# A hybrid decoder layer: queries in a stage of their own, sample states inside the chunk loop, softmax division straight from PSUM

## What was changed

The queries of all nine tiles, the samples' first, become a stage ahead of the chunks (18 units of 16 matmuls, with the samples' window attention and their z between them). In chunk c the samples 2c and 2c+1 are worked: ScalarE casts the state and makes a masked copy of B, TensorE takes eight narrow matmuls per sample for y (transposed, 4 columns each) in place of two masked ones of 512 columns, GpSimd scales the state, VectorE adds the update. `act_ov` is gone and VectorE divides out of PSUM; Silu of z of chunk c is taken in chunk c, ahead of the squares of y of chunk c-1. The mask table `selb` and its operand are dropped; buffers are laid out anew, and the second block of the output weights is loaded after the last of the scan. The core of the diff:

```diff
+    def pe_qstage():
+        for u, (i, h) in enumerate(UNITS):
+            pe_q(i, h, 0)
+            pe_q(i, h, 1)
+            if u >= 2:
+                pe_qtr(*UNITS[u - 2])
+            if u == 6:
+                pe_swa_scores()
+            if u == 9:
+                pe_swa_values()
+            if u == 14:
+                pe_swa_tr()
+        pe_qtr(*UNITS[16])
+        pe_qtr(*UNITS[17])
+        pe_z(8, 0, 0)
+        pe_z(8, 0, 1)
+        pe_decr()
+        pe_z(8, 1, 0)
+        pe_z(8, 1, 1)
+        pe.wait_ge(*at('act.z', 1, 8))
+        pe_atr(8, TS)
+    def pe_yo8(s):
...
+        pe.wait_ge(*at('act.sm', 'h0T', s))
...
+        o = bank(B.of[('yoT',)])
+        for j in range(8):
+            m = pe.matmul(o[:, j * 64 + 4 * s:j * 64 + 4 * s + 4], lhsT=h0T[s % 2][:, j * 128:(j + 1) * 128],
+                          rhs=CT[:, j // 4, HALF + 4 * s:HALF + 4 * s + 4], start=True, stop=True)
+        m.then_inc(*sig('pe.sm', 'yoT', s))
+    def pe_sst(s, g):
+        pe.wait_ge(*at('act.sm', 'bms', s))
+        if s == 0:
+            pe.wait_ge(*at('dve.xw', 'o', 8))
+        b = pe_bank(RL, ('sst', s, g), ('dve.sm', 'hn', s, g))
+        pe.matmul(bank(b), lhsT=bms[s % 2][:, g * 128:(g + 1) * 128], rhs=xw8[:, g * 512:(g + 1) * 512], start=True,
+                  stop=True).then_inc(*sig('pe.sm', 'sst', s, g))
...
     def pe_chunks():
...
         for c in range(8):
             pe_scores(c, 0)
             pe_seg(c, 0, 128, Um)
             pe_seg(c, 1, 128, Um)
-            pe_q(c + 1, 0, 0)
+            pe_z(c, 0, 0)
             if c >= 1:
                 pe_atr(c - 1, 128)
             pe_cb(c, 128)
             pe_su(c, 0)
             pe_scores(c, 1)
-            pe_q(c + 1, 0, 1)
+            pe_z(c, 0, 1)
             pe_su(c, 1)
             pe_yoff(c, 0)
             pe_pv(c, 0)
-            pe_q(c + 1, 1, 0)
+            pe_yo8(2 * c)
+            pe_sst(2 * c, 0)
             pe_yoff(c, 1)
             pe_seg(c, 2, 128, Um)
             pe_scores(c, 2)
             pe_pv(c, 1)
-            pe_q(c + 1, 1, 1)
+            pe_z(c, 1, 0)
             pe_seg(c, 3, 128, Um)
-            pe_qtr(c + 1, 0)
+            pe_sst(2 * c, 1)
+            pe_z(c, 1, 1)
             pe_scores(c, 3)
-            pe_z(c, 0, 0)
             pe_pv(c, 2)
+            pe_yo8(2 * c + 1)
+            pe_sst(2 * c + 1, 0)
             pe_ydiag(c, 128, 0)
-            pe_z(c, 0, 1)
+            pe_sst(2 * c + 1, 1)
             pe_ydiag(c, 128, 1)
             if c >= 1:
                 pe_ytr(c - 1, 128)
-            pe_qtr(c + 1, 1)
-            pe_z(c, 1, 0)
             pe_pv(c, 3)
-            pe_z(c, 1, 1)
-    def pe_sample_ssd():
...
+    def pe_sample_y():
...
-        for h in range(2):
-            pe_z(8, h, 0)
-            pe_z(8, h, 1)
+        pe_cb(8, TS)
...
-        pe_ytr(7, 128)
-        pe.wait_ge(*at('dve.sm', 'dtm'))
...
-        for s in range(NSB):
-            pe.wait_ge(*at('act.sm', 'h0T', s))
-            for g in range(2):
-                m = pe.matmul(bank(yb[g])[0:TS], lhsT=CTm[:, s, g, :], rhs=h0T[s % 2][:, g * 512:(g + 1) * 512],
-                              start=(s == 0), stop=(s == NSB - 1))
-            m.then_inc(*sig('pe.sm', 'h0m', s))
-            for g in range(2):
-                b = pe_bank(RS, ('sst', s, g), ('dve.sm', 'hn', s, g))
-                pe.matmul(bank(b), lhsT=Bm[:, s, g * 128:(g + 1) * 128], rhs=xw[0:TS, g * 512:(g + 1) * 512], start=True,
-                          stop=True).then_inc(*sig('pe.sm', 'sst', s, g))
+        pe.wait_ge(*at('act.sm', 'yoT'))
+        for g in range(2):
+            b = pe_bank(RL, ('yo', 8, g), ('dve.yo', 8, g))
+            for j in range(4):
...
         pe_ydiag(8, TS, 0)
         pe_ydiag(8, TS, 1)
+        pe_ytr(7, 128)
         pe_ytr(8, TS)
...
+    def act_qstage():
+        for u, (i, h) in enumerate(UNITS):
+            act_qc(i, h)
...
+        act_z(8, 0)
+        act.wait_ge(*at('pe.q', 1, 7))
+        act.wait_ge(*at('pe.sm', 'decr'))
+        act.activation(out=decr.rearrange("p b h -> p (b h)"), in_=bank(B.of[('decr',)])[:, 0:256], func=AF.Exp).then_inc(*sig('act.sm', 'decr'))
+        for s in range(2):
+            act_h0(s)
+        act_z(8, 1)
+        act_am(8, TS)
+    def act_h0(s):
+        act.wait_ge(*at('h0f%d' % (s % NH), s))
+        if s >= 2:
+            act.wait_ge(*at('pe.sm', 'yoT', s - 2))
+        act.activation(out=h0T[s % 2], in_=h0f[s % NH], func=AF.Copy).then_inc(*sig('act.sm', 'h0T', s))
+        if s >= 2:
+            act.wait_ge(*at('pe.sm', 'sst', s - 2, 1))
+        act.activation(out=bms[s % 2], in_=Bt[0:TS, 8, :], func=AF.Copy, scale=onehot[:, s:s + 1]).then_inc(*sig('act.sm', 'bms', s))
     def act_chunks():
-        act_qc(0, 0)
-        act_qc(0, 1)
         for c in range(8):
-            if c >= 1:
-                act_z(c - 1, 0)
-                act_z(c - 1, 1)
             act_scores(c, 0)
             act_dcx(c, 0, 128)
             act_dcx(c, 1, 128)
             if c >= 1:
                 act_am(c - 1, 128)
             act_scores(c, 1)
-            act_qc(c + 1, 0)
-            act_ov(c, 0)
             act_dcx(c, 2, 128)
             act_scores(c, 2)
+            act_dcx(c, 3, 128)
+            act_z(c, 0)
+            act_z(c, 1)
             if c >= 1:
                 act_ysq(c - 1, 128)
-            act_ov(c, 1)
-            act_qc(c + 1, 1)
-            act_dcx(c, 3, 128)
             act_scores(c, 3)
-            act_ov(c, 2)
+            if c < 7:
+                act_h0(2 * c + 2)
             if c >= 1:
                 act_mx(c - 1, 128)
-            act_ov(c, 3)
-    def act_sample_ssd():
-        act_z(7, 0)
-        act_z(7, 1)
+            if c < 7:
+                act_h0(2 * c + 3)
+    def act_sample_y():
         act_dcx(8, 0, TS)
...
+        act.wait_ge(*at('pe.sm', 'yoT', NSB - 1))
+        act.wait_ge(*at('pe.yo', 7, 1))
+        act.activation(out=yoTs, in_=bank(B.of[('yoT',)]), func=AF.Copy).then_inc(*sig('act.sm', 'yoT'))
         act_am(7, 128)
         act_dcx(8, 2, TS)
...
     def dve_att(j, u):
         g, half = PARTS[u]
-        o = ov[u % 2]
+        o = bank(B.of[('pv', j, u)]).rearrange("p (a d) -> p a d", a=4)
         h0 = 8 * g + 4 * half
-        dve.wait_ge(*at('act.swa', 'ov', j, u))
+        dve.wait_ge(*at('pe.swa', 'pv', j, u))
...
+    def dve_qstage():
+        dve.wait_ge(*at('ocv'))
...
+        for u, (i, h) in enumerate(UNITS):
+            dve_rope_q(i, h)
+            if u >= 2:
...
+            if u == 9:
+                dve_swa_out()
...
+        dve_xw('o', 0)
...
+    def dve_hn(s, g):
+        hg = h0f[s % NH][:, g * 512:(g + 1) * 512]
+        dve.wait_ge(*at('pool.hm', s))
+        dve.wait_ge(*at('pe.sm', 'sst', s, g))
+        tt(hg, hg, bank(B.of[('sst', s, g)]), ALU.add, 'dve.sm', 'hn', s, g)
     def dve_chunks():
-        dve.wait_ge(*at('ocv'))
-        for h in range(2):
-            dve_rope_q(0, h)
-        dve_xw('o', 0)
-        for h in range(2):
-            dve_qT(0, h)
         for c in range(8):
             dve_stm(c)
...
             dve_yoe(c, 128, 0)
+            dve_hn(2 * c, 0)
             dve_yoe(c, 128, 1)
             dve_att(c, 0)
-            dve_rope_q(c + 1, 0)
             dve_att(c, 1)
             dve_dcm(c, 128, 1)
-            dve_xw('o', c + 1)
+            dve_hn(2 * c, 1)
             if c >= 1:
                 dve_ymix(c - 1, 128)
-            dve_rope_q(c + 1, 1)
-            dve_qT(c + 1, 0)
+            dve_hn(2 * c + 1, 0)
             dve_att(c, 2)
             dve_yd(c, 128, 0)
+            dve_hn(2 * c + 1, 1)
+            if c < 7:
+                dve_xw('o', c + 1)
             dve_yd(c, 128, 1)
-            dve_qT(c + 1, 1)
-    def dve_sample_ssd():
...
+    def dve_sample_y():
...
-        dve.wait_ge(*at('act.sm', 'decr'))
-        for s in range(NSB):
-            h = h0f[s % NH]
-            dve.wait_ge(*at('act.sm', 'h0T', s))
-            tt(heads(h, 16), heads(h, 16), bc(decr[:, s, :].unsqueeze(2), [128, 16, 64]), ALU.mult)
-            vchain()
-            for g in range(2):
-                hg = h[:, g * 512:(g + 1) * 512]
-                dve.wait_ge(*at('pe.sm', 'sst', s, g))
-                tt(hg, hg, bank(B.of[('sst', s, g)]), ALU.add, 'dve.sm', 'hn', s, g)
...
-    def pool_chunks():
+    def pool_hm(s):
+        h = h0f[s % NH]
+        pool.wait_ge(*at('act.sm', 'h0T', s))
+        if s == 0:
+            pool.wait_ge(*at('act.sm', 'decr'))
+        ptt(heads(h, 16), heads(h, 16), bc(decr[:, s, :].unsqueeze(2), [128, 16, 64]), ALU.mult, 'pool.hm', s)
+    def pool_qstage():
         pool.wait_ge(*at('scv'))
         pool.wait_ge(*at('act.sxc', 11))
-        pool.wait_ge(*at('dve.dt', 'dtA', 's'))
+        pool.wait_ge(*at('dve.kv', 'vtok', 8))
+        pool.wait_ge(*at('pe.kvp', 'kv', 8))
         pool.wait_ge(*at('pe.xtrs', 9))
+        pool.dma_start(out=kcT, in_=ckt).then_inc(*sig('kct', by=16))
```

(170 more changed lines are left out.)

185 lines of the change are left out of this document (46 added, 139 removed).

## The computation

```python
proj = h @ lp['w_in']
z, xbc, dt_raw, q, k, v = jnp.split(proj, [s1, s2, s3, s4, s5], axis=-1)
y, ssm_new = ssd_scan(xs, dt, a, bmat, cmat, ssm0)      # state: (heads 16, 64, 128) for each sequence
y = y + xs * d_skip
g = (y * jax.nn.silu(z))
y = rmsnorm(g, gate_norm)                               # per group
q = rope(q, pos)
att = swa_banded(q, k, v, sinks)      # prompt: window 128
att = swa_cached(q, kcat, vcat, pos, k_pos, sinks)      # samples: cached keys and values
out = jnp.concatenate([y, att], axis=-1) @ lp['w_out']
# step of the scan: h_new = h * dec + st; the new state of every sample is an output
```

## The kernel as it stood

| | |
|---|---|
| time, median of 3 (lowest to highest) | 2077.51 us (2076.12 to 2077.81) |
| profiled execution: its time, span of its slowest core | 2078.76 us, 2077.5 us |
| busy share of the span: PE, DVE, ACT, POOL | 86%, 40%, 29%, 15% |
| chain that ended last, by engine | PE 66%, DVE 9%, ACT 8%, DMA 8%, issue 7% |
| granted TensorE clock of the slowest core, mean | 0.930 of full speed |

### One profiled run, no edit

How to read it: one execution, slowest core, us unless ns; L and a number is a source line. 1 busy time by engine, 2 the same in 40 slices (tenths; PEclk the granted TensorE clock), 3 DMA queues, 4 the chain that set the end, 5 groups by cost and what they waited for, 6 DMA issues and landing times.

```text
span 2077.5 us, 33930 instructions; the slowest of 8 cores (2054.3 to 2077.5 us)
## 1 busy us (share of the span) xinstructions
PE 1785.8 (86%) x12764; PEld 998.4 (48%) x12764; DVE 827.3 (40%) x1485; ACT 612.1 (29%) x918; POOL 319.1 (15%) x538
## 2 busy tenths in 40 slices
PE   2588898888884399896599999999999989999997
PEld 1245453434330144452344486446844764484464
DVE  2467765877757511507521132112301321141127
ACT  3788553555553200823920000000000000000004
POOL 0100113433330000012111011110201022021100
PEclk9799999999895599997899999999999999999998
DMA  8351355000058266649244437451643263145434
GB/s 235 78 135 52 47 82 91 1 1 1 1 85 271 91 140 129 121 86 161 46 62 63 65 52 107 68 80 27 96 78 61 36 108 67 37 68 99 79 82 172
DMA packets 72557, 174.46 MB, mean 84 GB/s; under 512 B 10544, under 2 KB 19504, under 8 KB 68784
## 3 DMA queue, kind: packets, MB, share of 16 engines
q0 software_dynamic: 55616, 111.24, 34.1%
q1 hardware_dynamic: 15776, 60.40, 9.0%
q10 hardware_dynamic: 1008, 0.67, 0.1%
HBM read 264.10 MB, written 21.42 MB: 137 GB/s over the span
## 4 chain that ended last, share of the span: by engine, by line
PE 66%; DVE 9%; ACT 8%; DMA 8%; issue 7%; POOL 1%; DVEq 0%; ACTq 0%; SPq 0%; POOLq 0%
PE ps L474 55%; DMA wu<-w_up 3%; PE ps L619 3%; ACT xn L1034 2%; PE ps L631 2%; DMA xine<-xpv 1%; PE ps L646 1%; DMA h0f<-sssm 1%; DVE cacc L1501 1%; ACT L1037 1%; DVE rden L1847 1%; DMA wblk<-cmk 1%; DMA s_ssm<-h0f 1%; PE ps L692 1%; DVE dcy L1431 1%
## 5 line engine op out<-in xcount | busy, mean ns | idle before, releaser
L474 PE MATMUL ps<-mixT,wg 128*128 128x512 bf16 (+1 forms) x2112 | 354.7, 322 | 21.5 <-DMA wu<-w_up 20.0
L474 PE MATMUL ps<-mixT,wu 128*128 128x512 bf16 (+1 forms) x2112 | 346.0, 317 | 0.0
L1394 ACT ACTIVATE sg<-ps 128x512 f32<-128x512 f32 x132 | 62.3, 472 | 884.8 <-PE ps L474 881.1
L1431 DVE TENSOR_TENSOR aT<-sg,ps 128x512 bf16<-128x512 f32 x132 | 70.1, 532 | 595.2 <-PE ps L474 594.7
L474 PE MATMUL ps<-wd,aT 128*128 128x256 bf16 x2432 | 271.0, 273 | 4.8 <-DVE aT L1431 3.7
L474 PEld LDWEIGHTS ps<-mixT,wg 128*128 128x128 bf16 x2112 | 163.3, 99 | 195.0 <-issue 34.2
L474 PEld LDWEIGHTS ps<-wd,aT 128*128 128x128 bf16 x2432 | 235.6, 98 | 32.3 <-issue 5.5
L474 PEld LDWEIGHTS ps<-mixT,wu 128*128 128x128 bf16 x2112 | 161.3, 98 | 166.1
L1431 DVE TENSOR_TENSOR resid<-resid,ps 128x256 f32<-128x256 f32 (+1 forms) x344 | 156.4, 463 | 172.4 <-PE ps L474 169.9
L474 PE MATMUL ps<-wblk,mixT 128*128 128x512 bf16 (+1 forms) x576 | 128.2, 383 | 1.1 <-ACT mixT L1243 1.1
L1501 DVE SCALAR_TENSOR_TENSOR cacc<-cbuf,cw,cacc 128x512 f32<-128x512 f32 x132 | 99.1, 751 | 73.1 <-ACT cacc L1065 63.3
(11 more groups left out here) (302 smaller groups left out, 2079.8 us busy)
## 6 DMA issues: line engine op xcount, KB each, us to landing
wg<-w_gate POOLq DMA_DIRECT2D x88, 256.0 KB, 8.3
wu<-w_up POOLq DMA_DIRECT2D x88, 256.0 KB, 12.4
wd<-w_down POOLq DMA_DIRECT2D x50, 320.0 KB, 6.0
xin<-xo SPq DMA_DIRECT2D x8, 1024.0 KB, 5.7
wblk<-w_out POOLq DMA_DIRECT2D x16, 512.0 KB, 15.2
h0f<-sssm SPq DMA_DIRECT2D x16, 512.0 KB, 5.5
s_ssm<-h0f SPq DMA_DIRECT2D x16, 512.0 KB, 4.2
xin<-xo SPq DMA_DIRECT2D x32, 256.0 KB, 9.4
```

The source lines that it names most:

```text
L474: i = pe.matmul(out, lhsT=lhs[k], rhs=rhs[k], start=(k == 0), stop=(k == n - 1))
L1394: act.activation(out=sg[k % 2][:, 0:gsz], in_=bank(B.of[('fg', n, c2, gi)])[:, 0:gsz], func=AF.Silu).then_inc(*sig('act.sg', n, c2, gi))
L1431: dve.tensor_tensor(out=out, in0=in0, in1=in1, op=op).then_inc(*sig(*(mark or ('dve.step',))))
```

## Measured

Change in run time: -1.2%.

| | before | after |
|---|---|---|
| median | 2077.66 us (2076.12 to 2079.86) | 2052.24 us (2050.57 to 2055.57) |
| ratio, 95% interval | | 0.9875 [0.9857, 0.9893] |
| profiled span of the slowest core | 2077.5 us | 2049.5 us |

What follows compares the result with a forecast made beforehand. The prediction took VectorE as the chunk loop's new limit, in place of TensorE; tail -97, query stage +69 and chunks -36 gave -64 us, about -59 with 5 held back: 2018 us, range 1996 to 2046.

Steps and rivals of the forecast that it cites:

- 5 us held back: Query stage: 5 us kept back from the forecast gain for stalls, such as the reciprocal of the samples' softmax on VectorE.
- The tail: After the chunk loop: the samples' serial stretch shrinks from about 122 us to some 25, taking about 97 us off.
- The query stage: Ahead of chunk 0: about 85 us of added work, about 15 filling an existing stretch, so chunk 0 starts 69 us later.
- The chunk: Chunk loop: VectorE stays near 25 us and becomes the limit; a chunk takes 28.5 us, eight give back 36 us.
- the way to the other side: Chunk loop: GpSimd's scalings slow VectorE or come late; chunk 37 us or more, time near 2085 us; chance of slower 0.03.

## Afterwards

### Why the prediction was wrong in size

**Main cause of the measured outcome.** The samples' serial tail, 122.7 us in which TensorE was busy for 54.1 at a mean granted clock of 0.56, shrank to 23.3 us, and nearly all of that (99.4 us) was paid back by the new query stage (94.0 us). What is left is mostly the eight chunks, 15.6 us shorter in all and not the 36 that were forecast. On the slowest core, with the tail counted from its first mask matmuls (607.6 us before, 686.0 after) to the first matmul of the output projection (730.3 and 709.3):

| stretch | before | after | difference | forecast |
|---|---|---|---|---|
| to the first score of chunk 0 | 348.3 us | 442.3 us | +94.0 | +69 |
| eight chunks | 259.3 | 243.7 | -15.6 | -36 |
| samples' tail | 122.7 | 23.3 | -99.4 | -97 |
| output projection to the end | 1347.2 | 1340.2 | -7.0 | 0 |
| sum | 2077.5 | 2049.5 | -28.0 | -64, with 5 us held back -59 |

**The tail: right.** That the samples' states leave the tail, and that it keeps some 25 us of last scan and norm, held: 97 us were forecast and 99.4 measured. The forecast read the clock as 0.50 from 608 us on; it is 0.50 from 634, and 0.76 ahead of that, which leaves its sum as it is.

**The query stage: the term was mis-sized by 25 us.** The forecast took 85 us for the stage, let 15 of them fill a stretch ahead of chunk 0, and held 5 back for stalls. The work was sized well: TensorE is busy for 87.6 us. But the stage is 106.0 us long, 18.5 us of it idle. And it saves 12.3 us ahead of chunk 0 and not 15 (chunk 0 of the kernel before starts at 348.3 us and not at the 346 of the forecast): it begins at 336.3 us, where the two units of the kernel before began (336.0), and TensorE's wait of 6.1 us ahead of them stands in both kernels.

TensorE idles in the stage 7.1 us for the load of the cached keys and values, 1.8 us for the exponentials behind it, and 6.9 us at its end: 2.4 for VectorE's copy of the turned queries, then 1.5 and 2.9 where the samples' z goes back and forth with ScalarE, which loads three tables of 1.28 us there. The load of the values took 32.7 us, against 14.0 us in the kernel before. It now starts 2 us ahead of the copies of the same caches from memory to memory; that these are the cause was not tested alone. The matmuls that wait read only the keys, which landed at 362.1 us, 1.2 us before TensorE had nothing else to do; they wait until 370.2 us because keys and values count on one semaphore. A wait for the keys alone was not run.

With the samples' attention put later in the stage, and nothing else moved, the 7.1 us were gone: the last step ahead of chunk 0 came 10.7 us earlier on the slowest core and 7.0 us earlier in the median of the eight cores (431.1 us, against 438.1 to 440.9 in the kernels that leave this stage alone). The ratio to before went from 0.9875 to 0.9844 [0.9822, 0.9865], some 6 us; the two intervals just overlap.

**The chunk: the step that failed was to scale VectorE's busy time.** The forecast took VectorE for the next limit, with 25 us of work and the old share of idle time, and so 28.5 us per chunk. Neither engine is busy throughout: TensorE for 24.2 us (28.6 before), VectorE for 20.6 (24.9 before; the forecast left the cheaper division out), and the chunk takes 30.9 (32.9 before). What was work on TensorE became waits: 6.6 us per chunk in place of 3.9. The chunk is closed by a loop through engines that each run their list in order: z on TensorE, Silu and squares on ScalarE, the scaled y, the state add and the division on VectorE, and back to TensorE for a free PSUM bank. One turn of it lies 18.2 us on TensorE, 6.6 on VectorE and 6.0 on ScalarE. In the kernel before a turn lay about 22 us on TensorE, 6.9 of them query matmuls, and only 1 on ScalarE. So the queries left the loop, and some 5 us of ScalarE that had lain beside it came in.

That it is the loop, and no single part, is what the runs say. Each took one suspect away, and a chunk hardly moved from 30.9 us: GpSimd's scaling of the states cut to a sixteenth, 30.9; the squares moved into idle time of ScalarE, 30.1; TensorE's wait filled with matmuls that nobody reads, so that the clock stayed at 0.98 instead of 0.83, 30.0; the state update of the samples left out whole, 29.2. Moving half of z into the wait at the chunk's end opened a wait where z had stood, and a chunk took 34.0. That move, the squares moved and the samples' attention put later, together, gave 30.5. So the way to the other side that the forecast named, GpSimd's scalings coming late or slowing VectorE, did not set the chunk either.

The trace shows why so little was gained: two paths through a chunk are nearly equally long. In the kernel after, VectorE has worked off its own list 0.9 us before TensorE has the matmul for the running state ready, so a shorter path on TensorE can gain about that much (an estimate from this one wait) before VectorE's list sets the chunk. With TensorE's wait filled, its path was 3.1 us shorter, the chunk 0.9 us, and the chain lay for 17.4 of 30.0 us on VectorE; with the state update left out it lay there for 16.6 of 29.2. Which links would have to go together to reach 28.5 us was not found. One that was not run: VectorE's two scalings of the running state take 3.4 us in a chunk, beside GpSimd's sum of the two parts of y, and 1.3 us ahead of the chunks, while GpSimd stood idle; they lie on VectorE's path.

**Three parts of the change by themselves.** With Silu of z put back behind the squares a chunk took 31.4 us; that part is worth about half a microsecond per chunk, and in the time no more than the intervals allow. The division straight from PSUM lowered VectorE's busy time, from 3.5 to 1.7 us per chunk; it was not undone alone. The rest, queries ahead and samples inside, is one exchange: 99.4 us out of the tail and 15.6 us out of the loop, against 94.0 us ahead of it.

**Open.** The 7 us after the start of the output projection, where TensorE's order did not change: core 0 took 1347.2 us there before, 1340.2 with the change, and from 1327.1 to 1345.8 in the runs that edit the change elsewhere, so it is no more than what runs differ by.

### What to carry to other kernels

When independent matmuls are taken out of an interleaved loop, do not divide the remaining work by the old busy share: follow one turn of the chain of waits without them, engine by engine, and take the length of that loop as the new period. Here that chain was 30.8 us long while no engine was busy for more than 24.2. A stage put ahead of a loop costs its full length unless the stretch before it really idles, so look for the instruction that its first matmul waits for. Then look for the second-longest path: it bounds what any mending of the longest can give. And do not price a load that moves by what it took at its old place (32.7 us here, 14.0 there).

### What the runs showed of the hardware

VectorE's division was stretched while its input stood in SBUF and GpSimd worked. Its rows in the chunks of the kernel before and after (shortest, median and longest ns):

```profile
L1431 DVE TENSOR_TENSOR att<-ov,den x32: 425/438/1741, 362.2 to 607.2; 128x256 bf16<-128x256 f32 x32
```

```profile
L1460 DVE TENSOR_TENSOR att<-ps,den x32: 423/424/425, 456.8 to 686.8; 128x256 bf16<-128x256 f32 x32
```

The longest kind in the kernel before ran beside a multiply of GpSimd and ended just behind it (455.39 + 1.90 = 457.29 us, and 455.83 + 1.74 = 457.57 us):

```profile
455.83 1.74 DVE L1431 TENSOR_TENSOR att<-ov,den 128x256 bf16<-128x256 f32 x1
```

```profile
455.39 1.90 POOL L1970 TENSOR_TENSOR xdt<-xs_t,dt_o 128x1024 bf16<-128x1024 bf16 x1
```

With one input in PSUM it takes 424 ns each time, though GpSimd is busier. The Trainium skill, page "SBUF — State Buffer", section "Who interferes with whom", says that a VectorE instruction with two SBUF inputs contends with a GpSimd instruction that reads SBUF, and one with at most one SBUF input, outside the two-port modes, does not; the trace agrees, with 1741 against 425 ns.

The granted clock followed the waits: between 616 and 620 us, where TensorE was busy for 1.3 of 4 us, it was 0.84 in the mean, and from 620 to 628 us it stood at 0.50, the lower of its two levels. With 16 more matmuls at the end of each chunk it was 0.98 over five chunks. The stretch behind the wait then took TensorE 3.9 us instead of 7.0, and yet this was worth only 0.9 us of a chunk of 30.9: the stretch lay on the longest path, but the path through VectorE's list was barely shorter.
